# Inverse roots of the norms: square root and reciprocal on two engines, or logarithm and exponential on ScalarE

## The edit

ScalarE alone makes the inverse root from the sum of squares, in two activations: Ln(sum / width + epsilon), then Exp(-0.5 times that). The epsilon is read from a small tile that VectorE fills at the start. VectorE's mean-plus-epsilon and reciprocal are gone, for the layer norm too. Where ScalarE makes the sum of squares (end, post, out), VectorE has nothing left between that and its own use of the inverse. The places in ScalarE's order at which the square roots stood are those at which the pairs of Ln and Exp now stand.

```diff
+        epsilon = fixed("epsilon", [2])
...
-            def norm_root(norm, tile):
-                act.wait_ge(*at("variance", norm.tag, tile))
-                A.activation(stats[:, 4 + tile:5 + tile], stats[:, 4 + tile:5 + tile], ACT.Sqrt).then_inc(
-                    *up("norm_roots", "root", norm.tag, tile))
+            def norm_inverse(norm, tile):
+
+                act.wait_ge(*at("squares", norm.tag, tile))
+                act.wait_ge(*at("epsilon_set"))
+                A.activation(stats[:, 4 + tile:5 + tile], stats[:, tile:tile + 1], ACT.Ln, scale=1.0 / norm.width,
+                             bias=epsilon[:, EPS.index(norm.eps):EPS.index(norm.eps) + 1]).then_inc(*up("norm_inverses"))
+                act.wait_ge(*now("norm_inverses"))
+                A.activation(stats[:, 8 + tile:9 + tile], stats[:, 4 + tile:5 + tile], ACT.Exp, scale=-0.5).then_inc(
+                    *up("norm_inverses", "inverse", norm.tag, tile))
 
             def norm_scale(norm, tile, before=None):
-                norm_root(norm, tile)
-                act.wait_ge(*at("inverse", norm.tag, tile))
+                norm_inverse(norm, tile)
+                act.wait_ge(*now("norm_inverses"))
...
                 if s == 4:
-                    act.wait_ge(*at("v_variance"))
-                    A.activation(stats[:, 4:8], stats[:, 4:8], ACT.Sqrt).then_inc(*up("v_root", "v_root"))
+                    act.wait_ge(*at("v_squares"))
+                    A.activation(stats[:, 4:8], stats[:, 0:4], ACT.Ln, scale=1.0 / W2,
+                                 bias=epsilon[:, EPS.index(LN_EPS):EPS.index(LN_EPS) + 1]).then_inc(*up("norm_inverses"))
+                    act.wait_ge(*now("norm_inverses"))
+                    A.activation(stats[:, 8:12], stats[:, 4:8], ACT.Exp, scale=-0.5).then_inc(
+                        *up("norm_inverses", "v_inverse"))
...
-            def norm_variance(norm, tile):
-                V.tensor_scalar(stats[:, 4 + tile:5 + tile], stats[:, tile:tile + 1], 1.0 / norm.width, norm.eps,
-                                ALU.mult, ALU.add).then_inc(*up("norm_stats", "variance", norm.tag, tile))
+            V.memset(epsilon[:, 0:1], EPS[0]).then_inc(*up("epsilon_set"))
+            V.memset(epsilon[:, 1:2], EPS[1]).then_inc(*up("epsilon_set", "epsilon_set"))
...
-            def norm_inverse(norm, tile):
-                dve.wait_ge(*at("root", norm.tag, tile))
-                V.reciprocal(stats[:, 8 + tile:9 + tile], stats[:, 4 + tile:5 + tile]).then_inc(
-                    *up("norm_stats", "inverse", norm.tag, tile))
...
                 for k, tile in step:
                     if k == 0:
                         norm_square(*pair_norms[n])
-                    if k == 1:
-                        norm_inverse(*pair_norms[n])
                     if k == 2:
                         norm_gain(*pair_norms[n])
...
                 y, r = norm.src(tile), resid[:, tile, :]
-                norm_inverse(norm, tile)
-                dve.wait_ge(*now("norm_stats"))
+                dve.wait_ge(*at("inverse", norm.tag, tile))
```

More of the change, by code:

```diff
@@ L50 @@
 EPS2, LN_EPS = 1e-6, 1e-5
+EPS = (EPS1, EPS2)
 ROT_HALF = 8
@@ L1221, in between_step @@
                     if k == 1:
-                        norm_root(end_norm, tile)
+                        norm_inverse(end_norm, tile)
                     if k == 3:
@@ L1350, in post_step @@
                     if k == 1:
-                        norm_root(post_norm, tile)
+                        norm_inverse(post_norm, tile)
                     if k == 3:
@@ L1378, in out_step @@
                     if k == 1:
-                        norm_root(out_norm, tile)
+                        norm_inverse(out_norm, tile)
             ending = turns(3, TILES, 2)
@@ L1438, in split_next @@
                         *up("low_dve", "item_low", n))
-            def norm_variance(norm, tile):
-                V.tensor_scalar(stats[:, 4 + tile:5 + tile], stats[:, tile:tile + 1], 1.0 / norm.width, norm.eps,
-                                ALU.mult, ALU.add).then_inc(*up("norm_stats", "variance", norm.tag, tile))
+            V.memset(epsilon[:, 0:1], EPS[0]).then_inc(*up("epsilon_set"))
+            V.memset(epsilon[:, 1:2], EPS[1]).then_inc(*up("epsilon_set", "epsilon_set"))
             def norm_square(norm, tile):
[L1445 to L1450, removed]
-                    dve.wait_ge(*now("norm_stats"))
[L1452 to L1456, removed]
-            def norm_inverse(norm, tile):
-                dve.wait_ge(*at("root", norm.tag, tile))
-                V.reciprocal(stats[:, 8 + tile:9 + tile], stats[:, 4 + tile:5 + tile]).then_inc(
-                    *up("norm_stats", "inverse", norm.tag, tile))
+                dve.wait_ge(*at(*norm.ready(tile)))
+                for event in norm.after:
+                    dve.wait_ge(*at(*event))
+                dve.wait_ge(*now("norm_stats"))
+                V.tensor_tensor_reduce(out=norm.squared[1][:, 0:norm.width], in0=norm.src(tile),
+                                       in1=norm.src(tile), scale=1.0, scalar=0.0, op0=ALU.mult, op1=ALU.add,
+                                       accum_out=stats[:, tile:tile + 1]).then_inc(
+                    *up("norm_stats", "squares", norm.tag, tile))
             def norm_gain(norm, tile):
@@ L1478, in vector_program @@
                         norm_square(mix_norm, tile)
-                    if k == 1:
-                        norm_inverse(mix_norm, tile)
                     if k == 2:
@@ L1627, in ffn_step @@
                         norm_square(ffn_norm, tile)
-                    if k == 1:
-                        norm_inverse(ffn_norm, tile)
                     if k == 2:
@@ L1830, in between_step @@
                 for k, tile in step:
-                    if k == 0:
-                        norm_square(end_norm, tile)
                     if k == 1:
-                        norm_inverse(end_norm, tile)
                         r = resid[:, tile, :]
-                        dve.wait_ge(*now("norm_stats"))
+                        dve.wait_ge(*at("inverse", "end", tile))
                         dve.wait_ge(*at("g_final_in"))
@@ L1841, in between_step @@
                         norm_square(pre_norm, tile)
-                    if k == 3:
-                        norm_inverse(pre_norm, tile)
                     if k == 4:
@@ L1992, in gating @@
                                            op1=ALU.add, accum_out=stats[:, s:s + 1]).then_inc(*up("centred"))
[L1993 to L1999, removed]
+                    if s == 3:
+                        mark("centred", "v_squares")
+                elif 5 <= s < 9:
                     n = s - 5
                     v = v_gate[:, n, :]
-                    dve.wait_ge(*now("v_stats"))
+                    dve.wait_ge(*at("v_inverse"))
                     dve.wait_ge(*at("ln_rows_in"))
@@ L2007, in gating @@
                     V.tensor_tensor(v, v, ln_rows[:, W2:2 * W2], ALU.add).then_inc(*up("v_normed", "v_normed", n))
-                elif s < 13:
+                elif 9 <= s < 13:
                     for g in (2 * (s - 9), 2 * (s - 9) + 1):
@@ L2045, in post_step @@
                 for k, tile in step:
-                    if k == 0:
-                        norm_square(post_norm, tile)
                     if k == 1:
@@ L2051, in post_step @@
                         norm_square(ff_norm, tile)
-                    if k == 3:
-                        norm_inverse(ff_norm, tile)
                     if k == 4:
@@ L2067, in out_step @@
                 for k, tile in step:
-                    if k == 0:
-                        norm_square(out_norm, tile)
                     if k == 1:
```

## The program it belongs to

```python
def rmsnorm(x, g):
    xf = x.astype(jnp.float32)
    y = xf * lax.rsqrt(jnp.mean(xf * xf, axis=-1, keepdims=True) + EPS)
    return (y * g.astype(jnp.float32)).astype(x.dtype)
```

## Where the time went without the edit

| what | value |
|---|---|
| time before, median of 3 runs (lowest to highest) | 2395.78 us (2391.69 to 2396.37) |
| time of the profiled execution | 2393.23 us |
| its span | 2391.5 us |
| PE busy | 2240.9 us, 94% |
| DVE busy | 1516.1 us, 63% |
| ACT busy | 987.5 us, 41% |
| POOL busy | 603.6 us, 25% |
| granted TensorE clock, mean | 0.965 of full |
| chain of waits that ended last | PE 62%, DVE 22%, ACT 8%, DMA 4%, issue 3% |
| square roots of one tile, on ACT (L937) | 36, median 202 ns |
| mean plus epsilon, on DVE (L1441) | 36, median 154 ns |
| reciprocals, on DVE (L1460) | 36, median 164 ns |

### Its profile

How to read it: one execution, slowest core, us unless ns; L and a number is a source line. 1 busy time by engine, 2 the same in 40 slices (tenths; PEclk the granted TensorE clock), 3 DMA queues, 4 the chain that set the end, 5 groups by cost and what they waited for, 6 DMA issues and landing times.

```text
span 2391.5 us, 27206 instructions
## 1 busy us (share of the span) xinstructions
PE 2240.9 (94%) x11009; PEld 1924.9 (80%) x11009; DVE 1516.1 (63%) x2307; ACT 987.5 (41%) x1434; POOL 603.6 (25%) x337
## 2 busy tenths in 40 slices
PE   6999998999899999989999999999899777999998
PEld 5756887889899999978888888888678556888887
DVE  3575345799998988847767777887842844332233
ACT  3453333333348998833333333323333434222322
POOL 1000002335453444414524434443210012000000
PEclk9999999999899999989999999999999768999999
DMA  3102233226357989987888888999422102222222
GB/s 148 54 18 70 94 123 115 71 89 211 115 176 281 345 337 356 344 291 286 318 300 307 318 295 330 367 355 357 177 80 88 36 12 76 97 97 96 99 96 81
DMA packets 127549, 448.63 MB, mean 188 GB/s; under 512 B 9408, under 2 KB 58688, under 8 KB 98752
## 3 DMA queue, kind: packets, MB, share of 16 engines
q1 hardware_dynamic: 31536, 225.46, 26.5%
q0 software_dynamic: 36864, 134.23, 15.4%
q10 hardware_dynamic: 59024, 87.20, 10.2%
HBM read 403.86 MB, written 42.99 MB: 187 GB/s over the span
## 4 chain that ended last, share of the span: by engine, by line
PE 62%; DVE 22%; ACT 8%; DMA 4%; issue 3%; ACTq 0%; POOL 0%; DVEq 0%
PE bank L432 19%; PE bank L433 19%; PE bank L434 19%; ACT hot_w L1163 2%; ACT staged L1178 2%; DMA row_xt_high<-in_u_experts,row_i 2%; ACT high L924 2%; DVE low L1436 2%; DVE hot L1785 1%; DVE resid L1700 1%; DMA raw<-in_v_experts 1%; DVE top_i L1648 1%; DVE key_score L1650 1%; PE bank L584 1%; DVE top_i L1654 1%
## 5 line engine op out<-in xcount | busy, mean ns | idle before, releaser
L1436 DVE TENSOR_TENSOR low<-raw,high 128x2048 fp32r<-128x2048 f32 x183 | 419.6, 2297 | 539.5 <-ACT high L924 538.2
L432 PE MATMUL bank<-xt_high,high 128*128 128x384 f32 (+1 forms) x1736 | 640.2, 369 | 28.4 <-ACT hidden L1118 11.6
L433 PE MATMUL bank<-xt_low,high 128*128 128x384 f32 (+1 forms) x1736 | 626.0, 361 | 0.0
L434 PE MATMUL bank<-xt_high,low 128*128 128x384 f32 (+1 forms) x1736 | 625.8, 361 | 0.0
L924 ACT ACTIVATE high<-raw 128x2048 fp32r<-128x2048 f32 x211 | 402.6, 1912 | 282.6 <-DMA raw<-in_weights 145.8
L432 PEld LDWEIGHTS bank<-xt_high,high 128*128 128x128 f32 x1736 | 331.0, 191 | 70.2 <-issue 37.6
L434 PEld LDWEIGHTS bank<-xt_high,low 128*128 128x128 f32 x1736 | 330.2, 190 | 28.5
L433 PEld LDWEIGHTS bank<-xt_low,high 128*128 128x128 f32 x1736 | 331.2, 191 | 26.9 <-issue 0.2
L432 PE MATMUL bank<-high,weight_high 128*128 128x512 f32 x768 | 299.1, 389 | 1.2 <-DVE weight_low L1826 1.1
L433 PE MATMUL bank<-low,weight_high 128*128 128x512 f32 x768 | 299.0, 389 | 0.0
L434 PE MATMUL bank<-high,weight_low 128*128 128x512 f32 x768 | 299.0, 389 | 0.0
(11 more groups left out here) (256 smaller groups left out, 3205.6 us busy)
## 6 DMA issues: line engine op xcount, KB each, us to landing
raw<-in_weights SPq DMA_DIRECT2D x83, 1024.0 KB, 4.8
raw<-in_u_tiles SPq DMA_DIRECT2D x64, 1024.0 KB, 6.6
raw<-in_v_experts SPq DMA_DIRECT2D x64, 1024.0 KB, 7.5
expert_gates<-staged ACTq DMA_DIRECT2D x12, 2048.0 KB, 10.5
gate_in<-expert_gates ACTq DMA_DIRECT2D x32, 768.0 KB, 11.4
spilled_hidden<-hidden ACTq DMA_DIRECT2D x20, 768.0 KB, 7.8
hidden<-spilled_hidden ACTq DMA_DIRECT2D x20, 768.0 KB, 9.2
resid<-in_x SPq DMA_DIRECT2D x4, 512.0 KB, 6.4
```

The source lines that it names most:

```text
L432: T.matmul(o, l[0], r[0], start=first, stop=False)
L433: T.matmul(o, l[0], r[1], start=False, stop=False)
L434: return T.matmul(o, l[1], r[0], start=False, stop=last)
L1436: V.tensor_tensor(low_items[n % RING][:, :], raw_items[n % RING][:, :], high_items[n % RING][:, :].bitcast(F32), ALU.subtract).then_inc(*u ...
```

## Measured

The edit cost 2.4% of the run time.

| | kernel before | changed kernel |
|---|---|---|
| time, median of 6 runs (lowest to highest) | 2396.07 us (2391.69 to 2397.36) | 2451.01 us (2447.01 to 2456.57) |
| ratio, with 95% interval | 1 | 1.024 (1.0223 to 1.0256) |
| span of the profiled execution | 2391.5 us | 2447.4 us |
| granted TensorE clock, mean | 0.965 | 0.956 |
| PE busy | 2240.9 us | 2240.9 us |

A forecast was written before the change was run, and what follows sets the result against it. The prediction took TensorE to bound the kernel overall, but to wait on ScalarE's scaled tiles at the norms; its terms with the loads summed to +57 us, about 2452 us, and it forecast 2450 us, range 2379 to 2464.

The forecast's parts named there:

- The open question, whether Ln's table also holds Exp: All 36 pairs: 0.6 that it doesn't, each pair costing two loads, 2.57 us; sharing, at 0.35, gives about 2384 us.
- End with pre, forecast +20 us from 5.1 us a tile: Both inverses of a tile in one chain repeating every 5.76 us; it grows by 5.1 us, 20 us over four tiles.
- Post with ff, forecast +16 us: Post and ff norms, woven like end and pre but with some slack: loads add about 16 us.
- Gate and attention norms, forecast 4.4 us a tile and +13 us: With the loads, ScalarE's own work becomes 4.4 us a tile against 2.73, adding 13 us over eight tiles.
- Mix +2, ffn +3, out +2.5 us: With the loads, the first norm adds 2 us, ffn 3 us, and the last tile of out 2.5 us.
- The gain from decoupling: Gate, attention and first norms: ScalarE no longer waits for VectorE's reciprocal; 10 us gained if Ln and Exp share the table.
- the layer norm's loads: Layer norm: its two loads go if Ln and Exp share the loaded table, saving up to 2.6 us; otherwise two stay.
- The 6 us of the gate and attention norms: Decoupling lets ScalarE run on there, at an estimated 1.9 us a tile, saving 6 us over eight tiles.
- The 4 us of the mix norm: First norm: the same coupling of ScalarE to VectorE's reciprocal, its removal worth some 4 us.
- the sum of +57 us: Whole kernel: the terms with two loads in each pair add to +57 us, about 2452 us.

The follow-up runs named there:

- the kernel with the shared table: The changed kernel with the table holding both Ln and Exp loaded at five places; 2385.08 us, ratio 0.9946 to the kernel before.

## Review

### Why the prediction was right

**The main cause.** Every Ln was preceded by a table load and every Exp by another: 72 loads of 1.283 us in the 36 pairs, where the square roots had 5, and most stood in chains that TensorE waits for: its waits for ScalarE's scaled tiles rose from 46.9 to 99.2 us, and the span by 55.9 us. With the table that holds both functions loaded by hand at five places, and nothing else changed, the kernel took 2385.08 us instead of 2451.01 us; with one load in each pair 2414.47 us; and the kernel before, with 71 such loads forced on its square roots and its reciprocals kept, 2459.06 us. The loads account for the entire loss and more: without them the change is a small gain, 0.54% by the ratio (0.37 to 0.70%) and 0.37% by the medians.

**The open question, whether Ln's table also holds Exp.** The forecast put 0.6 on "no, two loads a pair", and that came true: a load stands between Ln and Exp and another before the next Ln. No row of the kernel before bore on it, so this choice, which decides between about 2384 and 2452 us, was a bet, and the range covered both outcomes; what was worked out is the price of each. Which tables were loaded the trace does not name. But a table that holds both exists: loaded ahead, it served Ln and Exp in turn with no load between them. The Trainium skill, "ScalarE: Activation LUTs", section on table sets, says that one set holds both and that Ln followed by Exp needs one load; the run with that set loaded by hand bears out the first, and the changed kernel's 72 loads show that the second doesn't come by itself.

**End with pre, forecast +20 us from 5.1 us a tile.** Measured +18.8 us. The period of a tile went from 5.76 to 10.60 us. Both inverses of a tile, and so all four loads, lie in one loop from VectorE to ScalarE and back. The growth is 4.84 us and not four loads' 5.13 us, since the load ahead of the pre norm's Ln starts while VectorE still makes the sum of squares (from 1746.92 us, and from 1746.15 to 1747.38 us).

**Post with ff, forecast +16 us.** Measured +17.5 us; the slack in this stretch was smaller than the forecast took it to be.

**Gate and attention norms, forecast 4.4 us a tile and +13 us.** Measured 4.39 us a tile and +12.2 us. ScalarE was idle for half of each tile's time before (1.39 of 2.73 us), and its own work fills it now.

**Mix +2, ffn +3, out +2.5 us.** Measured +1.0, +3.3 and +4.6 us. Out was mis-sized: only the last tile's two loads were counted (+2.5 us from the last read of the squares to the end, as measured). But the loads of the earlier tiles hold up VectorE as well, which stands 4.34 us before each product with the inverse and so takes up the next tile's sum late; that made the tiles come every 7.48 us instead of 6.80 and cost the other 2.0 us.

**The gain from decoupling, forecast at 10 us, with up to 2.6 us for the layer norm's loads, were there no loads in the pairs (2384 us).** That kernel took 2385.08 us. The closeness of the total is in part luck, for the parts agree less well. The 6 us of the gate and attention norms measured 6.2 us, 1.96 us a tile for the forecast 1.9. The cause is shown: ScalarE had to wait for VectorE's reciprocal, which stood behind the previous tile's gain; with only that wait put back the stretch went from 23.30 to 28.26 us and the kernel from 2385.08 to 2392.76 us. The 4 us of the mix norm measured 2.9 us at the first product, but nothing of them was left at the start of the gate products. No gain from the layer norm's loads shows: the second attention takes 71.61 us with the two loads and 70.52 to 71.87 us in the three kernels without them, against 73.44 us before the change. That its stretch is about 2 us shorter either way goes with VectorE no longer standing for the square root (0.64 us idle before its reciprocal); the rest of it, and how much the granted clock (0.70 before, 0.73 after) has to do with it, stayed open. The experts (-1.2 us) and end with pre (-1.0 us), for which nothing was forecast, made up the rest.

So the sum of +57 us, for a measured +55, held because its large terms were counted in the loop that sets each stage's pace: four loads a tile where two engines wait for each other, and ScalarE's own work where ScalarE never idles. The errors that are left cancel by luck: out +2.0, post with ff +1.5 and 2.1 us in stretches that have no such pairs, against end with pre -1.2, mix -1.0, gate and attention -0.8, the second attention -1.8 and the experts -1.7 us.

### What to carry to other kernels

Before replacing an operation by two functions of the activation engine, ask not only whether one table holds both but which tables the program will load; count the ACT_TABLE_LOAD rows after the change, and if they come in pairs with the activations, load the common table by hand ahead of each stage that follows a use of another table (here five loads did for all 36 pairs). A load costs its full 1.28 us only where ScalarE is in the loop, so multiply by the loads in one turn of the loop that the slow engine waits for (here four per tile where the end and pre norms are woven), not by ScalarE's share of the span. And an engine's small operation can be dear for where it stands in its order: one reciprocal of 0.16 us, behind a gain, made each tile of the gate and attention norms 0.8 us longer (2.73 against 1.96 us).

### What the runs showed of the hardware that was not expected

- A load of the table that is already there costs the same as a switch: 1.28 us, and one of them in each pair cost 29 us of kernel time (2385.08 to 2414.47 us).
- In the changed kernel a load starts 0.01 to 0.02 us after the activation ahead of it ends, and the next activation 0.01 to 0.02 us after the load ends (a scaling ends at 1740.60 us, the load runs from 1740.61 to 1741.89 us, Ln starts at 1741.91 us). The Trainium skill, "ScalarE: Activation LUTs", section "What ACT_TABLE_LOAD costs", has 1283 ns for the load, and the traces agree; the drain of about 1.38 us that it adds to every switch to a different set shows in none of these rows, and four loads made a tile only 4.84 us longer.
- The time won at the start was gone again before the gate products, and a lower granted clock is the likely cause. The windows of the first attention (columns: from and to in us, length, then busy us and count of PE, PEld, DVE, ACT and POOL, the granted clock, the DMA share and GB/s), the kernel before:

```profile
120.00:150.00 30.00, 25.26 (x98) 14.59 (x97) 22.46 (x52) 17.66 (x50) 0.00 (x0) 0.92 0.11 35
150.00:180.00 30.00, 29.52 (x112) 16.13 (x112) 20.35 (x49) 17.02 (x53) 0.00 (x0) 0.96 0.00 1
180.00:210.00 30.00, 24.47 (x97) 14.24 (x97) 15.83 (x36) 13.15 (x30) 0.00 (x0) 1.00 0.13 44
```

  and the kernel with the shared table, which enters this stretch 2.9 us earlier:

```profile
120.00:150.00 30.00, 25.26 (x92) 13.41 (x90) 20.36 (x45) 15.85 (x44) 0.00 (x0) 0.89 0.10 35
150.00:180.00 30.00, 28.74 (x121) 17.10 (x120) 23.18 (x58) 18.50 (x61) 0.00 (x0) 1.00 0.00 1
180.00:210.00 30.00, 25.26 (x83) 13.55 (x83) 12.76 (x27) 10.98 (x22) 0.00 (x0) 0.89 0.12 44
```

  A window's clock is the mean of the time spent at its two levels, 2.4 GHz (1.00) and 1.2 GHz. The clock missing from full is 30 us x (0.08 + 0.04 + 0.00) = 3.6 us in the first and 30 us x (0.11 + 0.00 + 0.11) = 6.6 us in the second, and the stretch is 3.1 us longer. The work is the same; only its place in time differs. That the clock is the cause fits these numbers, but no run isolated it, and others fit less well: the kernel with one load in each pair enters 2.2 us earlier, lacks 5.1 us of clock in the same windows and is 1.1 us longer, and the kernel before with the forced loads, which enters 3.4 us later, also lacks 5.1 us and is 0.2 us longer.
